# Attention pipeline of a hybrid layer: q/gate preparation and head finish emitted in smaller atoms

## The chip, the cores and the metric

The kernel runs on all 8 cores of one Trainium2 chip. Each core has half of one of four sequences and shares nothing with the others but the memory. The metric is the device time of the slowest core in microseconds (us).

## The reference

One decoder layer on x of 4 x 4096 x 2048. After an RMS norm, one projection (2048 to 7168) gives three parts for a convolution branch and q, k, v and a gate for an attention branch of 16 heads of 64. Attention is a mixture of three dilated causal windows; both branches are gated by SiLU, concatenated and projected out.

```
h = rms_norm(x, norm_g);  z = h @ w_in
a_val, a_glu, a_gate, q, k, v, b_gate = split(z)
y_a = conv_branch(a_val, a_glu) * silu(a_gate)
q, k = per-head rms_norm(q), rms_norm(k)
for (window, dilation) in ((128,1), (512,4), (2048,16)): o_p, lse_p = band_attention(q, k, v)
o = sum_p softmax_p(lse_p) * o_p
y_b = o * silu(b_gate)
out = x + concat(y_a, y_b) @ w_out
```

## The kernel before, in words

**Stages.** A core takes its rows in four blocks of 1024. Blocks 0 and 1 (the rows before its own half) only give k and v; blocks 2 and 3 run the whole layer: stage_hT, stage_kv, stage_conv, stage_attn, stage_out. The change touches stage_attn alone, which runs twice.

**Attention pipeline.** Eight head pairs (hp 0 to 7) of two heads each. A head has 16 groups of score work (4 of dilation 1, 4 of dilation 4, 8 of dilation 16), so a pair has 32, and the loop takes two groups an iteration (GP = 2): 16 iterations to a pair, here numbered 0 to 15. Iteration it emits, in this order: the scores S of its own two groups (emit_S, L870 and L873, 8 matmuls, four banks in rotation); the exponential (ACT, L886) and mask product (DVE, L888) of the groups of iteration it-1; the value products PV of it-2 (emit_PV, L902 and L905, 8 matmuls, two banks in rotation); the evacuations into acc of it-3 (ACT copy L812 for dilation 1, DVE adds L820 for dilation 4 and L830 for dilation 16); then one step of the preparation of the next pair; then what is due of the deferred finish. Each engine runs its instructions strictly in the order in which they are emitted, and waits for the others by semaphores.

**Preparation.** prep_gen(hp+1) is a Python generator. For each half of 512 positions it projects q (16 matmuls of 512 columns into bank 6, mm4, L717), squares and copies that bank on ACT (L723, L724), sums the squares over a head by a matmul with ones (L727), forms the norm by Ln and Exp on ACT and one DVE product (L729, L731, L732), projects the gate into the same bank 6 (16 matmuls), and evacuates it by Exp, Ln, Exp on ACT and a DVE product into sgb (L737 to L741). After the second half, ACT copies q into two permuted layouts (L749 to L753). The generator yields 17 times, and the loop takes an iteration, mostly four projections, with the evacuation of a projection at the end of the step that completes it. q and gate share bank 6, so a projection's first matmul waits until the one before has been read out.

**Finish.** When a head's last group has been added (iteration 10 for head 0, iteration 2 of the next pair for head 1), SP stores the row of denominators (d_s<-acc), reads it back broadcast to 64 partitions (dno<-d_s), and after head 1 also issues the k and v of pair hp+2 (load_kv: kTw<-kT_s and seven vt<-v_s). Four iterations later, finish_head_dve emits in one piece Ln and Exp of [64,1024] on ACT (L846, L847) and two DVE products of that size (L849, L851) into mixT.

**Weights** come through three buffers by POOL's queue, 512 columns at a time (2 MB); a load waits until the buffer's last matmul is done. In an attention stage the gate's second load waits for the q matmuls of pair 3, the first w_out load for that pair's gate matmuls, and two more w_out loads likewise for pair 7.

## Time and profile before

| what | us |
|---|---|
| median of the runs shown (2 runs, 2786.49 to 2831.72) | 2809.1 |
| the profiled execution itself | 2658.18 |
| its span on the slowest core (core 4; the others 2602.7 to 2652.0) | 2656.6 |
| busy in the span: PE, DVE, ACT | 1923.2, 1010.5, 976.0 |

All rows below are of that one profiled execution, on core 4. PE is the matmul engine, ACT the scalar engine, DVE the vector engine, SP the queue that issues most DMAs, POOL the one that issues the weight loads. An arrow names what ended the idle time before an instruction. Instruction names with L are lines of the kernel.

### The profile page before, as it was taken

How to read it: one execution, taken by the hardware profiler on the slowest of the kernel's cores; microseconds unless marked ns; L12 is line 12 of the kernel's file. 1: busy time of each engine (PE TensorE's matmuls, PEld its weight loads, DVE VectorE, ACT ScalarE, POOL GpSimd, SP SyncE). 2: the span in 40 equal slices, each digit the busy share in tenths (PEclk: the TensorE clock that was granted, in tenths of full speed). 3: DMA queues.
4: the chain of work that ended last, by engine and by line, in shares of the span. 5: the costliest groups of instructions: out<-in, count | busy, mean ns of one | idle time of the engine just before them, and what ended most of it. 6: DMA issues, size and time to landing. Idle time of an engine off the chain costs nothing.

```text
span 2656.6 us, 33085 instructions; the slowest of 8 cores (2602.7 to 2656.6 us)
## 1 busy us (share of the span) xinstructions
PE 1923.2 (72%) x11328; PEld 994.4 (37%) x11520; DVE 1010.5 (38%) x1413; ACT 976.0 (37%) x1663; POOL 56.9 (2%) x54
## 2 busy tenths in 40 slices
PE   0486387348899895887878932897998677578589
PEld 0332233323344342454545411343443244345444
DVE  0310310031077571455554113115775336456422
ACT  0430430143044541566663003313445156466400
POOL 0000000000000000000000000000000000000000
PEclk9998599669899998898986975998999889899689
DMA  8246436945504425335353883242442342632555
GB/s 150 99 80 118 132 64 105 185 110 91 96 1 64 64 32 86 81 76 108 87 93 77 171 195 117 56 78 58 64 64 32 55 91 73 111 69 73 94 119 171
DMA packets 250259, 245.05 MB, mean 92 GB/s; under 512 B 116048, under 2 KB 214736, under 8 KB 245488
## 3 DMA queue, kind: packets, MB, share of 16 engines
q0 software_dynamic: 101152, 104.86, 27.2%
q1 hardware_dynamic: 148944, 138.06, 18.7%
q8 instruction: 96, 1.57, 0.2%
q14 instruction: 67, 0.55, 0.1%
HBM read 313.94 MB, written 33.82 MB: 131 GB/s over the span
## 4 chain that ended last, share of the span: by engine, by line
PE 53%; DMA 19%; ACT 13%; DVE 7%; issue 6%; ACTq 0%; SPq 0%; DVEq 0%; POOLq 0%
PE PP L519 9%; PE PP L406 9%; PE PP L453 8%; PE PP L969 8%; PE PP L717 5%; DMA xt<-xe 5%; DMA vt<-v_s 5%; PE PP L565 4%; PE PP L902 2%; PE PP L653 2%; DMA d_s<-acc 2%; PE PP L870 2%; DMA v_s<-vnat 2%; ACT pt L886 2%; PE PP L905 2%
## 5 line engine op out<-in xcount | busy, mean ns | idle before, releaser
L406 PE MATMUL PP<-hT,wbuf 128*128 128x512 bf16 x1506 | 342.2, 385 | 12.1 <-DVE vnat L436 8.1
L717 PE MATMUL PP<-hT,wbuf 128*128 128x512 bf16 x956 | 267.5, 406 | 78.1 <-DMA wbuf<-w_in 33.8
L381 PE MATMUL PP<-ident,xn 128*128 128x128 bf16 x512 | 59.2, 309 | 306.2 <-DVE xn L372 196.8
L886 ACT ACTIVATE pt<-PP 128x256 bf16<-128x256 f32 (+1 forms) x512 | 217.9, 487 | 110.2 <-PE PP L873 101.8
L519 PE MATMUL PP<-hT,wbuf 128*128 128x512 bf16 x998 | 230.4, 389 | 35.3 <-DMA v_s<-vnat 25.5
L888 DVE TENSOR_TENSOR pt<-pt,mask 128x256 bf16<-128x256 bf16 (+1 forms) x512 | 169.6, 354 | 221.6 <-ACT pt L886 214.4
L969 PE MATMUL PP<-wbuf,mixT 128*128 128x512 bf16 x1002 | 227.7, 387 | 18.4 <-DVE mixT L851 12.7
L902 PE MATMUL PP<-pt,vt 128*65 128x128 bf16 x1024 | 167.0, 242 | 99.0 <-DVE acc L830 51.0
L406 PEld LDWEIGHTS PP<-hT,wbuf 128*128 128x128 bf16 x1536 | 151.8, 99 | 196.8 <-issue 21.1
L453 PE MATMUL PP<-wbuf,hT 128*128 128x512 bf16 x1004 | 220.8, 379 | 5.5 <-ACT kln L423 4.0
L381 PEld LDWEIGHTS PP<-ident,xn 128*128 128x128 bf16 x512 | 52.1, 144 | 313.3 <-issue 313.3
L902 PEld LDWEIGHTS PP<-pt,vt 128*65 128x65 bf16 x1024 | 120.0, 122 | 128.2 <-issue 117.4
L363 ACT ACTIVATE sq<-xt 128x2048 bf16<-128x2048 f32 x32 | 61.1, 1909 | 286.7 <-issue 165.2
L905 PE MATMUL PP<-pt,vt 128*65 128x128 bf16 x1024 | 163.6, 239 | 0.0
L519 PEld LDWEIGHTS PP<-hT,wbuf 128*128 128x128 bf16 x1024 | 101.7, 100 | 162.4 <-issue 47.4
L969 PEld LDWEIGHTS PP<-wbuf,mixT 128*128 128x128 bf16 x1024 | 101.8, 100 | 143.9 <-issue 28.9
L717 PEld LDWEIGHTS PP<-hT,wbuf 128*128 128x128 bf16 x1024 | 93.6, 102 | 159.5 <-issue 101.2
L453 PEld LDWEIGHTS PP<-wbuf,hT 128*128 128x128 bf16 x1024 | 99.9, 98 | 126.3 <-issue 6.4
L565 PE MATMUL PP<-ubf,wd 128*128 128x512 bf16 x602 | 136.5, 384 | 12.0 <-ACT wd L559 11.7
L426 DVE SCALAR_TENSOR_TENSOR kTo<-PP,qkg,kln 128x1024 bf16<-128x1024 f32 x32 | 41.1, 1284 | 264.5 <-ACT kln L425 264.5
L559 ACT ACTIVATE wd<-ident,convw 128x128 bf16<-128x128 bf16 x304 | 122.0, 401 | 28.0 <-ACT wd L559 1.9
L905 PEld LDWEIGHTS PP<-pt,vt 128*65 128x65 bf16 x1024 | 127.4, 125 | 0.0
(104 smaller groups left out, 2364.1 us busy)
## 6 DMA issues: line engine op xcount, KB each, us to landing
wbuf<-w_in POOLq DMA_DIRECT2D x40, 2048.0 KB, 21.2
xt<-xe SPq DMA_DIRECT2D x32, 1024.0 KB, 5.7
vt<-v_s SPq DMA_DIRECT2D x32, 520.0 KB, 4.6
wbuf<-w_out POOLq DMA_DIRECT2D x8, 2048.0 KB, 20.6
xr<-xe SPq DMA_DIRECT2D x64, 256.0 KB, 4.7
out<-ot SPq DMA_DIRECT2D x64, 256.0 KB, 3.6
kTw<-kT_s SPq DMA_DIRECT2D x16, 768.0 KB, 9.0
v_s<-vnat SPq DMA_DIRECT2D x4, 2080.0 KB, 12.2
```

What stands on the lines that cost most here:

```text
L381: P.pe(lambda e, b=b, c8=c8, c=c: e.transpose(out=bank_bf(b)[:, c8, :], in_=n_t[:, c * 128:(c + 1) * 128], identity=ident[:]), R=[n_r, con ...
L406: P.pe(lambda e, p=p, half=half, c=c: e.matmul(PP[p][:, half * 512:half * 512 + 512], lhsT=wb[:, c, j * 128:(j + 1) * 128], rhs=hT[:, c, h ...
L453: P.pe(lambda e, b=b, c=c, tt=tt, wb=wb: e.matmul(bank_ap(b), lhsT=hT[:, c, tt * 128:(tt + 1) * 128], rhs=wb[:, c, :], start=(c == 0), sto ...
L519: P.pe(lambda e, half=half, ck=ck: e.matmul(PP[p][:, half * 512:half * 512 + 512], lhsT=wb[:, ck, j * 128:(j + 1) * 128], rhs=hT[:, ck, ha ...
L559: P.act(lambda e, n_=n_, k=k, c=c, wd_t=wd_t: e.activation(out=wd_t[:, n_, :], in_=ident[:], func=AF.Copy, scale=convw[:, c, k:k + 1]), R= ...
L565: P.pe(lambda e, half=half, n_=n_, k=k, pc=pc, wd_t=wd_t, ub_t=ub_t: e.matmul(PP[pc][:, half * 512:half * 512 + 512], lhsT=wd_t[:, n_, :], ...
L717: P.pe(lambda e, c=c: e.matmul(bank_ap(BQ), lhsT=wb[:, c, j * 128:(j + 1) * 128], rhs=hT[:, c, half * 512:half * 512 + 512], start=(c == 0 ...
L886: P.act(lambda e: e.activation(out=v(p_t[:]), in_=v(bank_ap(sb)), func=AF.Exp, scale=0.125), R=[preg[sb]], W=[p_r])
L888: P.dve(lambda e: e.tensor_tensor(out=v(p_t[:]), in0=v(p_t[:]), in1=v(mask[:]), op=ALU.mult), R=[p_r, const_r], W=[p_r])
L902: P.pe(lambda e, oc=oc, base=base, vA=vA: e.matmul(bank_ap(ob)[0:65, oc:oc + QN], lhsT=v_t[:, vA, h, :], rhs=p_t[:, base:base + QN], start ...
L905: P.pe(lambda e, oc=oc, base=base, vB=vB: e.matmul(bank_ap(ob)[0:65, oc:oc + QN], lhsT=v_t[:, vB, h, :], rhs=p_t[:, base + QN:base + 2 * Q ...
L969: P.pe(lambda e, b=b, c=c, tt=tt, wb=wb: e.matmul(bank_ap(b), lhsT=mixT[:, c, tt * 128:(tt + 1) * 128], rhs=wb[:, c, :], start=(c == 0), s ...
```

## The change

The generator is cut into atoms of two projections or one ACT or DVE instruction, and the loop takes four atoms an iteration. The square and the copy, each instruction of the norm, the two permutes and each instruction of the gate's evacuation become atoms of their own; the norm's instructions alternate with the first gate projections. finish_head_dve becomes eight atoms of half the size ([64,512]), two due in each iteration from the third after the evacuation on. sgb gets a third buffer.

```diff
--- before.py
+++ after.py
@@ -665,7 +665,7 @@
         qTn = [A.arena(f"qTn{i}", [128, TB], BF16) for i in range(2)]
         q4b = [A.arena(f"q4b{i}", [128, 4, 256], BF16) for i in range(2)]
         q16b = [A.arena(f"q16b{i}", [128, 17, 64], BF16) for i in range(2)]
-        sgbb = [A.arena(f"sgb{i}", [128, TB], BF16) for i in range(2)]
+        sgbb = [A.arena(f"sgb{i}", [128, TB], BF16) for i in range(3)]
         qsq, qsq_r = A.arena("qsq", [128, 512], BF16)
         qraw, qraw_r = A.arena("qraw", [128, 512], F32)
         qln, qln_r = A.arena("qln", [128, 512], F32)
@@ -707,7 +707,7 @@
         def prep_gen(hp):
             i = hp % 2
             j = hp % 4
-            (qn_t, qn_r), (q4_t, q4_r), (q16_t, q16_r), (sg_t, sg_r) = qTn[i], q4b[i], q16b[i], sgbb[i]
+            (qn_t, qn_r), (q4_t, q4_r), (q16_t, q16_r), (sg_t, sg_r) = qTn[i], q4b[i], q16b[i], sgbb[hp % 3]
 
             half_box = [0]
 
@@ -745,38 +745,62 @@
             def g_comb(half):
                 pass
 
-            def permute():
+            def permute_a():
                 P.act(lambda e: e.copy(out=q4_t[:], in_=qn_t[:].rearrange("p (j r) -> p r j", r=4)),
                       R=[qn_r], W=[q4_r])
+
+            def permute_b():
                 P.act(lambda e: e.copy(out=q16_t[:, 0:16, :], in_=qn_t[:].rearrange("p (j r) -> p r j", r=16)),
                       R=[qn_r], W=[q16_r])
                 P.act(lambda e: e.copy(out=q16_t[:, 16:17, :], in_=qn_t[:, 0:64].rearrange("p (r j) -> p r j", r=1)),
                       R=[qn_r], W=[q16_r])
 
+            def mm2(kind, half, c0):
+                wb, w_r = get_w(kind, hp)
+                for c in range(c0, c0 + 2):
+                    P.pe(lambda e, c=c: e.matmul(bank_ap(BQ), lhsT=wb[:, c, j * 128:(j + 1) * 128],
+                                                 rhs=hT[:, c, half * 512:half * 512 + 512],
+                                                 start=(c == 0), stop=(c == 15)),
+                         R=[w_r] + hT_r[4 * half:4 * half + 4], W=[preg[BQ]])
+
             for half in range(2):
-                half_box[0] = half
-                for c0 in (0, 4, 8):
-                    mm4("q", half, c0)
+                hs_ = slice(half * 512, half * 512 + 512)
+                for c0 in range(0, 16, 2):
+                    mm2("q", half, c0)
                     yield
-                mm4("q", half, 12)
-                q_evac()
+                P.act(lambda e: e.activation(out=qsq[:], in_=bank_ap(BQ), func=AF.Square), R=[preg[BQ]], W=[qsq_r])
                 yield
-                q_norm(half)
+                P.act(lambda e: e.copy(out=qraw[:], in_=bank_ap(BQ)), R=[preg[BQ]], W=[qraw_r])
+                yield
+                side = [
+                    lambda: P.pe(lambda e: e.matmul(bank_ap(BN), lhsT=onesbd[:], rhs=qsq[:], start=True, stop=True),
+                                 R=[qsq_r, const_r], W=[preg[BN]]),
+                    lambda: P.act(lambda e: e.activation(out=qln[:], in_=bank_ap(BN), func=AF.Ln, bias=RMS_EPS,
+                                                         scale=1.0 / 64), R=[preg[BN]], W=[qln_r]),
+                    lambda: P.act(lambda e: e.activation(out=qln[:], in_=qln[:], func=AF.Exp, scale=-0.5),
+                                  R=[qln_r], W=[qln_r]),
+                    lambda hs_=hs_: P.dve(lambda e: e.scalar_tensor_tensor(
+                        out=qn_t[:, hs_], in0=qraw[:], scalar=qkg[:, 0:1], in1=qln[:], op0=ALU.mult, op1=ALU.mult),
+                        R=[qraw_r, qln_r, const_r], W=[qn_r]),
+                ]
                 if half == 1:
-                    g_comb(0)
-                mm4("bg", half, 0)
+                    side += [None, permute_a, permute_b]
+                for n_, c0 in enumerate(range(0, 16, 2)):
+                    mm2("bg", half, c0)
+                    yield
+                    if n_ < len(side) and side[n_] is not None:
+                        side[n_]()
+                        yield
+                P.act(lambda e: e.activation(out=bth[:], in_=bank_ap(BQ), func=AF.Exp, scale=-1.0),
+                      R=[preg[BQ]], W=[bth_r])
                 yield
-                mm4("bg", half, 4)
-                if half == 1:
-                    permute()
+                P.act(lambda e: e.activation(out=bth[:], in_=bth[:], func=AF.Ln, bias=1.0), R=[bth_r], W=[bth_r])
                 yield
-                mm4("bg", half, 8)
+                P.act(lambda e: e.activation(out=bth[:], in_=bth[:], func=AF.Exp, scale=-1.0), R=[bth_r], W=[bth_r])
                 yield
-                mm4("bg", half, 12)
-                g_evac()
+                P.dve(lambda e, hs_=hs_: e.tensor_tensor(out=sg_t[:, hs_], in0=bank_ap(BQ), in1=bth[:], op=ALU.mult),
+                      R=[preg[BQ], bth_r], W=[sg_r])
                 yield
-            g_comb(1)
-            yield
 
         def run_all(gen):
             for _ in gen:
@@ -839,18 +863,26 @@
             P.dma("sp", d_s[di], a_t[64:65, :], R=[a_r], W=[ds_r[di]])
             P.dma("sp", dno[0:64, :], d_s[di].partition_broadcast(64), R=[ds_r[di]], W=[dno_r])
 
-        def finish_head_dve(hp, h):
+        def finish_head_atoms(hp, h):
             a_t, a_r = acc[h]
             hb = 64 * h
-            sg_t, sg_r = sgbb[hp % 2]
-            P.act(lambda e: e.activation(out=dno[0:64, :], in_=dno[0:64, :], func=AF.Ln), R=[dno_r], W=[dno_r])
-            P.act(lambda e: e.activation(out=dno[0:64, :], in_=dno[0:64, :], func=AF.Exp, scale=-1.0),
-                  R=[dno_r], W=[dno_r])
-            P.dve(lambda e: e.tensor_tensor(out=dno[hb:hb + 64, :], in0=a_t[0:64, :], in1=dno[0:64, :], op=ALU.mult),
-                  R=[a_r, dno_r], W=[dno_r])
-            P.dve(lambda e: e.tensor_tensor(out=mixT[hb:hb + 64, 8 + hp, :], in0=dno[hb:hb + 64, :],
-                                            in1=sg_t[hb:hb + 64, :], op=ALU.mult),
-                  R=[dno_r, sg_r], W=[mix_r[8 + hp]])
+            sg_t, sg_r = sgbb[hp % 3]
+            atoms = []
+            for hf in range(2):
+                cs = slice(hf * 512, hf * 512 + 512)
+                atoms.append(lambda cs=cs: P.act(lambda e: e.activation(out=dno[0:64, cs], in_=dno[0:64, cs], func=AF.Ln),
+                                                 R=[dno_r], W=[dno_r]))
+                atoms.append(lambda cs=cs: P.act(lambda e: e.activation(out=dno[0:64, cs], in_=dno[0:64, cs], func=AF.Exp,
+                                                                        scale=-1.0), R=[dno_r], W=[dno_r]))
+            for hf in range(2):
+                cs = slice(hf * 512, hf * 512 + 512)
+                atoms.append(lambda cs=cs: P.dve(lambda e: e.tensor_tensor(
+                    out=dno[hb:hb + 64, cs], in0=a_t[0:64, cs], in1=dno[0:64, cs], op=ALU.mult),
+                    R=[a_r, dno_r], W=[dno_r]))
+                atoms.append(lambda cs=cs: P.dve(lambda e: e.tensor_tensor(
+                    out=mixT[hb:hb + 64, 8 + hp, cs], in0=dno[hb:hb + 64, cs], in1=sg_t[hb:hb + 64, cs], op=ALU.mult),
+                    R=[dno_r, sg_r], W=[mix_r[8 + hp]]))
+            return atoms
 
         def emit_S(G):
             hp, h, QN = G["hp"], G["h"], G["QN"]
@@ -914,7 +946,8 @@
             if G["fin"] is not None:
                 fhp, fh = G["fin"]
                 finish_head_dma(fhp, fh)
-                deferred.append((it + 4, lambda: finish_head_dve(fhp, fh)))
+                for k_, atom in enumerate(finish_head_atoms(fhp, fh)):
+                    deferred.append((it + 3 + k_ // 2, atom))
                 if fh == 1 and fhp + 2 < 8:
                     load_kv(fhp + 2)
 
@@ -940,7 +973,8 @@
                 if 0 <= gi < n:
                     emit_evac(groups[gi], it)
             if gen is not None:
-                next(gen, None)
+                for _ in range(4):
+                    next(gen, None)
             while deferred and deferred[0][0] <= it:
                 deferred.pop(0)[1]()
         for _, fn in deferred:
```

## Rows read from the trace of the kernel before

**Rows 1.** Windows, all engines: a stretch with preparation work, and the last head pair's. Columns: length, busy (x instructions) per engine, TensorE clock, DMA share, GB/s.

```profile
1238.00:1281.00 43.00, 32.64 (x301) 20.25 (x304) 25.53 (x52) 29.50 (x57) 0.00 (x0) 0.96 0.27 68
...
1388.00:1440.00 52.00, 37.08 (x286) 28.93 (x287) 32.09 (x61) 25.59 (x50) 0.00 (x0) 0.58 0.39 70
```

**Rows 2.** Timeline, SP and ACT: one loop of head finishes. Columns: start, duration, what.

```profile
1259.29 0.24 SPq L135 DMA_DIRECT2D d_s<-acc  x1
...
1262.16 21.35 SPq L135 DMA_DIRECT2D vt<-v_s  x7
1283.67 0.95 SPq L135 DMA_DIRECT2D d_s<-acc  x1
1287.42 0.48 SPq L135 DMA_DIRECT2D dno<-d_s  x1
...
1291.15 1.05 ACT L846 ACTIVATE dno<-dno 64x1024 f32<-64x1024 f32 x1
...
1302.56 0.25 SPq L135 DMA_DIRECT2D d_s<-acc  x1
```

**Rows 3.** Timeline, PE: one undisturbed iteration.

```profile
1259.50 1.03 PE L717 MATMUL PP<-hT,wbuf 128*128 128x512 bf16 x4
1260.46 0.24 PE L870 MATMUL PP<-q4b,kTw 64*128 64x128 bf16 x1
...
1261.50 1.03 PE L717 MATMUL PP<-hT,wbuf 128*128 128x512 bf16 x4
```

**Rows 4.** Groups by shape, 1061 to 1440 us. Columns: busy us, mean ns | idle before, releasers.

```profile
L902 PE MATMUL PP<-pt,vt 128*65 128x128 bf16 x512 | 84.7, 244 | 52.3 <-DVE acc L830 28.0 <-DVE acc L820 22.9 <-DVE pt L888 1.4
...
L886 ACT ACTIVATE pt<-PP 128x512 bf16<-128x512 f32 x128 | 69.7, 601 | 57.7 <-PE PP L873 52.4 <-DVE acc L830 2.9 <-DVE pt L888 2.3
...
L886 ACT ACTIVATE pt<-PP 128x256 bf16<-128x256 f32 x128 | 40.7, 372 | 3.2 <-PE PP L873 2.9
...
L820 DVE TENSOR_TENSOR acc<-PP,acc 65x512 f32<-65x512 f32 x32 | 34.5, 1078 | 0.8 <-PE PP L905 0.8
...
L851 DVE TENSOR_TENSOR mixT<-dno,sgb 64x1024 bf16<-64x1024 f32 x16 | 19.5, 1220 | 1.7
...
L751 ACT COPY q16b<-qTn 128x1024 bf16<-128x1024 bf16 x7 | 14.3, 2044 | 0.0
...
L749 ACT COPY q4b<-qTn 128x1024 bf16<-128x1024 bf16 x7 | 7.7, 1102 | 2.8 <-DVE qTn L732 2.8
```

**Rows 5.** Timeline, PE, ACT and DVE: bank 6 handed from gate to the next projection.

```profile
1271.50 0.81 PE L717 MATMUL PP<-hT,wbuf 128*128 128x512 bf16 x3
...
1272.41 0.60 ACT L737 ACTIVATE bth<-PP 128x512 f32<-128x512 f32 x1 [2.36 <-PE PP L717]
...
1274.62 0.69 DVE L741 TENSOR_TENSOR sgb<-PP,bth 128x512 bf16<-128x512 f32 x1 [0.96 <-ACT bth L740]
...
1275.57 0.59 PE L717 MATMUL PP<-hT,wbuf 128*128 128x512 bf16 x2 [1.15 <-DVE pt L888]
```

**Rows 6.** Windows of 1 us, columns as in rows 1.

```profile
1296.00:1297.00 1.00, 0.00 (x0) 0.00 (x0) 1.00 (x4) 1.00 (x4) 0.00 (x0) 1.00 0.00 0
...
1298.00:1299.00 1.00, 0.88 (x3) 0.29 (x2) 1.00 (x4) 0.00 (x0) 0.00 (x0) 0.50 0.00 0
```

**Rows 7.** Timeline, PE: one step of four projections at the low clock.

```profile
1066.53 1.89 PE L717 MATMUL PP<-hT,wbuf 128*128 128x512 bf16 x4
```

**Rows 8.** Timeline, POOL, SP and ACT: weight loads beside a finish, both blocks.

```profile
1188.99 1.14 POOL L135 DMA_DIRECT2D wbuf<-w_in  x1 [167.80 <-PE PP L873]
...
1199.31 1.06 ACT L846 ACTIVATE dno<-dno 64x1024 f32<-64x1024 f32 x1 [2.17 <-DMA dno<-d_s]
...
2266.29 1.14 POOL L135 DMA_DIRECT2D wbuf<-w_in  x1 [162.85 <-PE PP L873]
...
2267.50 7.56 SPq L135 DMA_DIRECT2D d_s<-acc  x1
...
2295.37 1.06 ACT L846 ACTIVATE dno<-dno 64x1024 f32<-64x1024 f32 x1 [20.94 <-DMA dno<-d_s]
```

## Prediction

> **What bounds the kernel now.** I read the windows by stage first, then the timeline of one head pair, engine by engine, then the groups with their waits. The change lies wholly in the two attention stages, and there in the periods of one head pair (16 iterations). Two stores of denominators for head 1 in succession stand 43.27 us apart [rows 2]; I take that as the period before. In it ACT is busy for 29.5 of 43 us, PE for 32.6, at a clock of 0.96 [rows 1]: neither is full, so what counts is who waits for whom.
>
> An undisturbed iteration lasts 2.00 us: four projections 0.96 (from their start to the next scores), scores and PV 1.04 [rows 3]. Sixteen of these would be 32.0; the other 11 us are waits. The largest by name are PE's, before PV, on DVE's additions into acc (28.0 and 22.9 us in one stage [rows 4]); what delays those additions is ACT and DVE work that comes in lumps. The second kind is the hand-over of bank 6: from the last gate matmul (1271.50 + 0.81 = 1272.31) to the next projection at 1275.57 is 3.26 us, in which Exp, Ln, Exp and the product run [rows 5]. The third is the finish: its load waits behind 21.35 us of vt issues on SP, so that head 0's dno is issued 28.13 us after head 1's store, and its Ln starts 31.86 us after it [rows 2].
>
> **The change, part by part.** Counting atoms gives 26 for half 0 and 28 for half 1, 54 in all. At four an iteration they are used up in iteration 13; iterations 14 and 15 get none. So the work is cut finer but comes earlier, and matmuls come in clumps. Projections per iteration: 8, 8, 2, 4, 6, 4 (gate of half 0 complete in iteration 5), then 4, 8, 4, 4, 4, 6, 2 and none in 13 to 15. Before it was four in each. I follow the chain that sets the period, from the start of iteration 0.
>
> *A, iterations 0 to 5, PE sets it.* Six scores and PV at 1.04 make 6.2; 32 projections at 0.24 make 7.7; the ones matmul 0.2; and the wait for square and copy beyond the scores and PV that cover it about 0.3. Sum 14.4. The norm's instructions now stand behind exponentials that are ready, and DVE's product no longer holds up the masks: cost nothing, the cover is PE's own matmuls.
>
> *B, hand-over of bank 6 in iterations 5 and 6.* The three gate instructions took 2.2 us from first start to product (1272.41 to 1274.62 [rows 5]), 0.73 each. Now the four atoms of iteration 5 end with Exp and Ln; behind them on ACT come the first two finish atoms of head 1 (Ln and Exp, half size), then iteration 6's two exponentials, and only then the last gate Exp. A half-size finish instruction has no row; half of 1.05 [rows 2] is 0.53 and a full 128 x 512 one is 0.60 [rows 5], 0.7 with its gap, which I take, as the nearer in shape. Two gate steps 1.4, two finish atoms 1.4, a pair of exponentials about 0.63 (two of 0.37 [rows 4] overlap less than fully): 3.4. On DVE two masks (0.5), the 1.08 addition into acc [rows 4] and the product of 0.69 [rows 5] still follow: 5.7 in all, against 3.26 before. PE's projection waits for it, and behind it in PE's queue stand the scores of iteration 7, for which ACT and DVE then wait too. Bounds: 3.3 (as now) to 6.4.
>
> *C, iterations 6 to 8, PE.* Sixteen projections 3.8 and two scores and PV 2.1: 5.9.
>
> *D, iterations 8 to 14, ACT without a gap.* Square and copy 1.2; four pairs of large exponentials at 1.08 (two of 0.60 overlap) and three of small at 0.63: 6.2; two copies into acc 1.0; the norm's Ln and Exp 1.4; permutes 1.10, 2.04 [rows 4] and a small one, 3.3; the gate's three 2.1; four finish atoms 2.8. Sum 18.0. PE has only some 20 projections to set against it, 2 of them after iteration 11, and scores need the exponentials of two iterations back.
>
> A to D make 44.0, and about 0.3 for PV behind a late addition: 44.3 at full clock, 1.0 above the present 43.27. The removed lumps (an ACT piece of two times 1.05 and a DVE piece of two times 1.22 [rows 2, 4]) are thus won back in A and lost in B.
>
> *The clock.* When PE ran dry behind ACT and DVE (0.00 busy at 1296), the granted clock went from 1.00 to 0.50 by 1298 and the projections there ran slowly [rows 6]; with scores and PV alone, in the pair without preparation, it stands at 0.58 on average [rows 1]. 0.50 is 1.2 of 2.4 GHz. Four projections took 1.89 us at that level [rows 7] and 1.03 at the other [rows 3]: 0.215 lost on each. The wait in B leaves PE without a projection for almost 6 us; iterations 12 to 15 hold two in some 12 us, and then eight come at once. I count 4 to 8 slow ones after B (0.9 to 1.7; I take 1.2), and eight after D with slow scores (1.2 to 3.4; 2.1). The period is then 47.6, 4.3 more than now; the one cold stretch that the period has now is in the 43.27. Bounds on the difference: -2 (below) to +7.
>
> *The loads.* The gate's second load and two later ones are released by the last q matmul of half 1, which moves from iteration 11 to 8, to before head 0's store. Where such a load was issued 1.2 us ahead of that store, ACT waited 20.94 us for dno; in the other block, with the load at 1188.99, it waited 2.17 [rows 8]. There are four such periods. Since the longer period asks for dno later, I take +5 in all, with bounds of -20 and +38. The Trainium skill ("DMA: Bandwidth & Descriptors", section on queues, rings and completion order) has each DMA engine alternate between queues packet by packet; by that rule a store of 4 KB hardly suffers from another queue's weights, and the sum would hold 0 here. The row with 20.94 us speaks against it, and the row decides.
>
> *The rest.* The pair without preparation has its two finishes in pieces: between 0 and 2.4 us won, I take 2 a stage, 4. At the end of a stage nothing hides the finish: four ACT atoms at 0.7 for two of 1.05, four DVE ones at 0.65 for two of 1.22, 0.9 a stage, 1.8. The third sgb buffer removes no wait that shows, 0. On SP and POOL no issue is added.
>
> Sum: 14 periods x 4.3 = 60.2; two of them without head 1's finish, -2.8; -4 + 1.8 + 5. That is +60. The profiled execution would go from 2658.2 to 2718. The runs shown lie 151 us above it, with a median of 2809.1; I add the 60 there: 2869. A measurement of this kernel tells about 2% (56 us) from no change.
>
> **The rivals.**
> 1. *The lumps were the bound, and splitting them pays.* For it: the 50.9 us of waits on additions [rows 4]. The place is iteration 6: it decides in favour if the projection there waits no longer than 3.3 us, as now. But then dno becomes late: from head 1's store to head 0's Ln is not less than 28.1 plus its landing, and from there to the next store it is 11.4 now [rows 2]; with the Ln one iteration earlier that loop is about 41.3. So at most 2 us a period: 14 x 2 = 28, 2781. A wait on SP's queue takes the place of those on DVE.
> 2. *Clumps cost, but the clock stays.* Half-idle stretches may hold it at full speed, as most of the present ones do (0.96 [rows 1]). Then 14 x 1.0 and 1 for the rest: 15, 2824.
> 3. *The earlier loads hit head 0's store in both blocks.* For it: rows 8. Against it: ACT is later too. Two light cases become heavy, 2 x 18.8 = 38 in place of 5, on top of the forecast: 2902.
>
> **How the numbers follow.** Forecast 0.48, with an own range of 2834 to 2900 and seven tenths of it beyond 2%; rival 1 0.16, half of that faster by over 2% if vt issues shrink too; rival 2 0.22; rival 3 0.14. Slower 0.34 + 0.14 = 0.48; same 0.14 + 0.22 + 0.08 = 0.44; faster 0.08. The range reaches above rival 3, to 2925, and down past rival 1: one execution of the present kernel ran 151 us below the median, and one like it would end near 2718, so the low end is 2715.
>
> **What would show it.** Right: a period of 46 to 49 us between head 1's stores; in iteration 6 a wait of 4 to 6 us before a projection, ended by the gate product; ACT without gaps from iteration 8 to 14; granted clock of a full window near 0.8 rather than 0.96; the waits of PV on additions much smaller in iterations 0 to 5. Wrong: periods under 43, or projections of iteration 0 at full clock (then rival 2), or Ln of head 0 waiting for dno in every period (rival 1).

## The result, and the profile after

The changed kernel took 2697.88 us (median of 11 runs), the kernel before 2670.44 us (median of 10, the two shown beforehand among them). Some executions of both were disturbed (before: 2749.8 us and more, with the two of the median 2809.1 on which the forecast of 2869 stood; after: 2781.0 and more), and the ratio compares the others alone: 1.0133, 95% interval 1.0102 to 1.0164, so 1.3% slower, some 35 us. In the profiled execution the span goes from 2656.6 us (core 4) to 2711.1 (core 1), the slowest core each time; over all eight cores the mean of the spans goes from 2641.4 to 2669.4, up 28.0.

The page of the kernel after (the span, busy time, the granted clock by slices, and two groups: busy, mean ns | idle before):

```profile
span 2711.1 us, 33463 instructions; the slowest of 8 cores (2624.7 to 2711.1 us)
...
PE 2011.1 (74%) x11520; PEld 1028.2 (38%) x11520; DVE 1024.4 (38%) x1477; ACT 980.0 (36%) x1727; POOL 56.9 (2%) x54
...
PEclk9987598559899998887885995898999988788789
...
L761 PE MATMUL PP<-hT,wbuf 128*128 128x512 bf16 x1024 | 303.4, 434 | 116.4 <-ACT pt L918 61.0
...
L934 PE MATMUL PP<-pt,vt 128*65 128x128 bf16 x1024 | 176.1, 251 | 29.7 <-DVE acc L844 22.5
```

and the same two groups of the page of before:

```profile
L717 PE MATMUL PP<-hT,wbuf 128*128 128x512 bf16 x956 | 267.5, 406 | 78.1 <-DMA wbuf<-w_in 33.8
...
L902 PE MATMUL PP<-pt,vt 128*65 128x128 bf16 x1024 | 167.0, 242 | 99.0 <-DVE acc L830 51.0
```

PE's idle time ahead of PV, nearly all of it put down to additions, fell from 99.0 to 29.7 us (each page is of its own slowest core), as the finer cut meant. But much of the waiting only moved: the projections (now L761) wait 116.4 us in place of 78.1, 61.0 of it for the exponentials (L918), the scores 83.8 in place of 63.0, and each projection is slower (434 ns in place of 406). The next view is the timeline of core 4 after, one hand-over of bank 6 between two stores of head 1:

```profile
1244.82 0.24 SPq L135 DMA_DIRECT2D d_s<-acc  x1
...
1252.82 0.81 PE L761 MATMUL PP<-hT,wbuf 128*128 128x512 bf16 x3
...
1253.73 0.60 ACT L794 ACTIVATE bth<-PP 128x512 f32<-128x512 f32 x1 [2.99 <-PE PP L761]
...
1254.95 0.61 ACT L873 ACTIVATE dno<-dno 64x512 f32<-64x512 f32 x1
1255.66 0.63 ACT L875 ACTIVATE dno<-dno 64x512 f32<-64x512 f32 x1
1256.19 0.63 ACT L918 ACTIVATE pt<-PP 128x256 bf16<-128x256 f32 x2
...
1256.72 0.62 ACT L799 ACTIVATE bth<-bth 128x512 f32<-128x512 f32 x1
...
1258.11 0.67 DVE L801 TENSOR_TENSOR sgb<-PP,bth 128x512 bf16<-128x512 f32 x1
1259.04 1.86 PE L761 MATMUL PP<-hT,wbuf 128*128 128x512 bf16 x4 [4.20 <-ACT pt L918]
...
1292.80 0.24 SPq L135 DMA_DIRECT2D d_s<-acc  x1
```

From the end of the gate's last matmul (1252.82 + 0.81) to the next projection are 5.41 us, where [rows 5] gave 3.26: two finish atoms (L873, L875) and a pair of exponentials (L918) stand between the gate's second and third step. The profile names an exponential as what ended the projection's wait; the gate's product, which frees the bank, ends at 1258.78, just ahead of it. The four projections behind the wait take 1.86 us, not 1.03. The windows of that period (length, busy of PE, PEld, DVE, ACT, POOL, clock, DMA share, GB/s) show what the clock does:

```profile
1253.00:1259.00 6.00, 1.84 (x19) 1.15 (x17) 2.18 (x5) 5.00 (x11) 0.00 (x0) 0.96 0.18 33
1259.00:1265.00 6.00, 5.96 (x26) 3.01 (x27) 4.82 (x10) 0.88 (x3) 0.00 (x0) 0.50 0.24 37
1265.00:1271.00 6.00, 5.74 (x52) 3.17 (x50) 1.40 (x4) 2.98 (x6) 0.00 (x0) 0.97 0.69 140
1271.00:1277.00 6.00, 5.71 (x55) 3.65 (x57) 3.64 (x9) 6.00 (x11) 0.00 (x0) 1.00 0.35 84
1277.00:1283.00 6.00, 3.00 (x38) 2.57 (x37) 2.89 (x7) 5.67 (x12) 0.00 (x0) 0.95 0.00 1
1283.00:1287.00 4.00, 3.32 (x28) 2.67 (x27) 3.67 (x9) 2.78 (x7) 0.00 (x0) 0.50 0.00 0
```

PE is busy 1.84 of 6 us in the hand-over, and then works at 0.50 (1.2 of 2.4 GHz) for six; ACT runs almost without a gap from 1271 to 1283 (11.67 of 12), PE has 3.00 of 6 at the end of it, and is at 0.50 again.

**Periods on all cores.** For the rest I take, from SP's timeline of every core and both attention stages, the time between successive stores of head 1 (16 lists of seven periods a kernel, p0 to p6, one profiled execution each). These are means over cores, while the ratio goes by the slowest core, so the two need not go in step. "Clean" is the mean of p0, p3 and p4, where no weights load; "load" is p1 + p5, in which weights do; "stage" runs from the first store of head 0 to the last of head 1. The kernel before that ran beside them took 2665 us with the e runs, 2661 with f and 2675 with g (means of the executions that the ratios use), so ratios of different letters are comparable only to about half a per cent.

| kernel | ratio to before [95%] | clean | load | stage |
|---|---|---|---|---|
| before | 1 | 45.0 | 103.8 | 344.5 |
| after | 1.0133 [1.0102, 1.0164] | 48.0 | 110.9 | 353.3 |
| e1_finish_only | 1.0134 [1.0100, 1.0169] | 48.4 | 110.0 | 368.4 |
| e2_generator_only | 1.0144 [1.0108, 1.0180] | 47.6 | 120.5 | 364.2 |
| e3_even | 1.0110 [1.0063, 1.0158] | 49.3 | 107.4 | 362.9 |
| e4_finish_plus4 | 1.0102 [1.0075, 1.0129] | 46.0 | 119.8 | 352.7 |
| f1_before_two_banks | 0.9947 [0.9920, 0.9974] | 43.1 | 109.3 | 338.0 |
| f2_after_two_banks | 1.0060 [1.0029, 1.0091] | 44.4 | 126.9 | 354.4 |
| f3_loads_after_store | 1.0009 [0.9971, 1.0048] | 47.7 | 94.9 | 344.8 |
| f4_split_kv | 1.0144 [1.0088, 1.0201] | 47.8 | 111.9 | 363.1 |
| g1_before_banks_loads | 0.9794 [0.9760, 0.9829] | 43.1 | 89.3 | 331.5 |
| g2_after_banks_loads | 0.9843 [0.9781, 0.9905] | 44.5 | 91.7 | 334.8 |
| g3_before_loads | 0.9860 [0.9827, 0.9892] | 45.3 | 94.1 | 342.1 |
| g4_after_filled | 1.0069 [1.0035, 1.0104] | 45.3 | 121.0 | 352.4 |

Before has two kinds of clean period, 28 of 48 near 43.3 us and 20 near 47.4; after has one (47.3 to 51.5; without four on cores 2 and 3, in which the granted clock also stands at 0.81 for a time, the mean is 47.9). In windows of 3 us the two kinds differ without exception: in the 28 short periods the granted clock stays at 1.00 through the first hand-over, in the 20 long ones it falls behind it, to 0.50 to 0.65. In after it falls there in all 48. Over the clean periods its mean is 0.93 before and 0.85 after. Core 4, on which the forecast read its 43.27, had the short kind in every clean period of both stages; core 0 had the long kind in four of six. Its windows of 1 us behind one hand-over, and the projections there:

```profile
1262.00:1263.00 1.00, 0.61 (x8) 0.48 (x8) 0.18 (x1) 0.91 (x3) 0.00 (x0) 1.00 0.23 12
1263.00:1264.00 1.00, 0.00 (x0) 0.00 (x0) 0.85 (x3) 1.00 (x4) 0.00 (x0) 0.78 0.46 86
1264.00:1265.00 1.00, 0.81 (x3) 0.29 (x4) 1.00 (x5) 0.49 (x2) 0.00 (x0) 0.50 0.01 2
```

```profile
1264.19 1.86 PE L717 MATMUL PP<-hT,wbuf 128*128 128x512 bf16 x4 [1.25 <-DVE pt L888]
```

and core 4 of before at the hand-over of [rows 5]:

```profile
1273.00:1274.00 1.00, 0.19 (x4) 0.22 (x5) 0.66 (x2) 0.82 (x3) 0.00 (x0) 1.00 0.02 2
1274.00:1275.00 1.00, 0.42 (x8) 0.26 (x5) 0.38 (x1) 1.00 (x4) 0.00 (x0) 1.00 0.11 19
1275.00:1276.00 1.00, 0.43 (x2) 0.23 (x3) 1.00 (x4) 0.97 (x2) 0.00 (x0) 1.00 0.38 81
```

The waits are alike in length (1.25 and 1.15 us by name; 3.35 and 3.26 from the gate's last matmul to the next projection), yet core 0 falls to 0.50 and core 4 stays at 1.00. I read this as a kernel that stood close to the fall, which some periods took; why just these was not tested. After the change every period has it.

### The profile page after: what moved, and what is told of

Its sections match the earlier page's. It is cut to its first block, busy times and chain, and to the rows that moved or that the text cites. A ratio compares the mean times of both kernels' runs of the same rounds, so it can differ in the third digit from the quotient of the medians.

```text
span 2711.1 us, 33463 instructions; the slowest of 8 cores (2624.7 to 2711.1 us)
## 1 busy us (share of the span) xinstructions
PE 2011.1 (74%) x11520; PEld 1028.2 (38%) x11520; DVE 1024.4 (38%) x1477; ACT 980.0 (36%) x1727; POOL 56.9 (2%) x54
## 4 chain that ended last, share of the span: by engine, by line
PE 54%; DMA 20%; ACT 12%; DVE 8%; issue 6%; SPq 0%; ACTq 0%; DVEq 0%; POOLq 0%
PE PP L406 9%; PE PP L453 9%; PE PP L519 9%; PE PP L761 7%; PE PP L565 4%; DMA xt<-xe 4%; PE PP L1003 4%; DMA xr<-xe 4%; DMA d_s<-acc 2%; PE PP L934 2%; DMA wbuf<-w_in 2%; PE PP L902 2%; PE PP L653 2%; DMA vt<-v_s 2%; DMA v_s<-vnat 2%
## 5 line engine op out<-in xcount | busy, mean ns | idle before, releaser
L761 PE MATMUL PP<-hT,wbuf 128*128 128x512 bf16 x1024 | 303.4, 434 | 116.4 <-ACT pt L918 61.0
L406 PE MATMUL PP<-hT,wbuf 128*128 128x512 bf16 x1536 | 351.9, 391 | 9.3 <-DVE vnat L436 9.3
L918 ACT ACTIVATE pt<-PP 128x256 bf16<-128x256 f32 (+1 forms) x512 | 221.8, 487 | 113.5 <-PE PP L905 76.5
L519 PE MATMUL PP<-hT,wbuf 128*128 128x512 bf16 x1024 | 233.5, 391 | 32.4 <-DMA v_s<-vnat 24.3
L453 PE MATMUL PP<-wbuf,hT 128*128 128x512 bf16 x1024 | 240.2, 401 | 4.5 <-ACT kln L423 4.0
L406 PEld LDWEIGHTS PP<-hT,wbuf 128*128 128x128 bf16 x1536 | 153.2, 100 | 202.1 <-issue 38.3
L934 PE MATMUL PP<-pt,vt 128*65 128x128 bf16 x1024 | 176.1, 251 | 29.7 <-DVE acc L844 22.5
L761 PEld LDWEIGHTS PP<-hT,wbuf 128*128 128x128 bf16 x1024 | 102.5, 109 | 232.8 <-issue 179.6
L937 PE MATMUL PP<-pt,vt 128*65 128x128 bf16 x1024 | 172.8, 247 | 0.0
L519 PEld LDWEIGHTS PP<-hT,wbuf 128*128 128x128 bf16 x1024 | 102.2, 100 | 161.8 <-issue 47.5
L902 PE MATMUL PP<-q16b,kTw 64*128 64x128 bf16 x512 | 96.7, 261 | 83.8 <-ACT pt L918 83.8
L934 PEld LDWEIGHTS PP<-pt,vt 128*65 128x65 bf16 x1024 | 125.1, 127 | 60.4 <-issue 47.8
L426 DVE SCALAR_TENSOR_TENSOR kTo<-PP,qkg,kln 128x1024 bf16<-128x1024 f32 x32 | 41.1, 1283 | 271.6 <-ACT kln L425 271.6
L937 PEld LDWEIGHTS PP<-pt,vt 128*65 128x65 bf16 x1024 | 133.1, 130 | 0.0
## 6 DMA issues: line engine op xcount, KB each, us to landing
wbuf<-w_in POOLq DMA_DIRECT2D x40, 2048.0 KB, 19.1
```

What stands on the lines that cost most here:

```text
L406: P.pe(lambda e, p=p, half=half, c=c: e.matmul(PP[p][:, half * 512:half * 512 + 512], lhsT=wb[:, c, j * 128:(j + 1) * 128], rhs=hT[:, c, h ...
L453: P.pe(lambda e, b=b, c=c, tt=tt, wb=wb: e.matmul(bank_ap(b), lhsT=hT[:, c, tt * 128:(tt + 1) * 128], rhs=wb[:, c, :], start=(c == 0), sto ...
L519: P.pe(lambda e, half=half, ck=ck: e.matmul(PP[p][:, half * 512:half * 512 + 512], lhsT=wb[:, ck, j * 128:(j + 1) * 128], rhs=hT[:, ck, ha ...
L761: P.pe(lambda e, c=c: e.matmul(bank_ap(BQ), lhsT=wb[:, c, j * 128:(j + 1) * 128], rhs=hT[:, c, half * 512:half * 512 + 512], start=(c == 0 ...
L902: P.pe(lambda e, base=base, rhs=rhs, kA0=kA0, ks=ks: e.matmul(bank_ap(sb)[:, base:base + QN], lhsT=k_t[hb:hb + 64, sl(kA0, 128, ks)], rhs=rhs,
L918: P.act(lambda e: e.activation(out=v(p_t[:]), in_=v(bank_ap(sb)), func=AF.Exp, scale=0.125), R=[preg[sb]], W=[p_r])
```

## The experiments

**The parts alone.** e1 is the kernel before with the split finish and the third sgb buffer, e2 the kernel after with the finish in one piece. Of the edits, here and below, only the lines that matter are shown, and "..." in them is left out.

```diff
 e1, on before:
-                deferred.append((it + 4, lambda: finish_head_dve(fhp, fh)))
+                for k_, atom in enumerate(finish_head_atoms(fhp, fh)):
+                    deferred.append((it + 3 + k_ // 2, atom))
 e2, on after: these lines the other way round
```

> The old preparation (one step an iteration) with the new finish in eight half-size atoms and the third sgb buffer. Theory A (the loss is the hand-over of bank 6 behind the finish, and the slow clock after it): the steps of four projections stay, so PE is never without projections for long; periods of 43 to 45 us with few of 47.5, ratio to before 0.985 to 1.00. Rival B (the split finish itself is the loss, 0.2 us of fixed cost on each of 8 more ACT and DVE instructions and a wait for dno one iteration earlier): periods of 46 or more, ratio 1.005 to 1.015.

> The new preparation (four atoms an iteration) with the old finish in one piece, four iterations after the evacuation. Theory A: the finish now stands behind the gate's last Exp in iteration 6, so the hand-over is about 4 us instead of 5.4, but the finish lumps ACT at its end: periods of 45 to 47.5, ratio 1.00 to 1.01. Rival C (the clumped projections alone are the loss, whatever the finish does): periods of 47.5 to 48.5 as in the changed kernel, ratio 1.01 to 1.02.

Measured: clean periods of 48.4 and 47.6, ratios 1.0134 and 1.0144. On the slowest core each part alone costs what both cost together; by the mean stage it costs more (368.4 and 364.2 against 353.3: e2 has heavier load periods, e1 a longer first pair, p2 and last pair). For e2 that is what rival C said. The shorter periods that theory A expected of e1 did not come. Rival B's numbers did, but not its price: ACT is busy 10.2 us more in the whole kernel (986.2 for 976.0), 0.6 a pair, and head 0's Ln waits for dno in 4 of 48 clean periods, 0.7 us at most. The windows of e1 on core 4, at one hand-over:

```profile
1339.00:1340.00 1.00, 0.00 (x0) 0.00 (x0) 0.15 (x1) 0.91 (x4) 0.00 (x0) 1.00 0.00 0
1340.00:1341.00 1.00, 0.20 (x1) 0.13 (x2) 0.97 (x2) 1.00 (x4) 0.00 (x0) 1.00 0.45 98
1341.00:1342.00 1.00, 1.00 (x4) 0.29 (x2) 0.90 (x2) 0.27 (x1) 0.00 (x0) 0.51 0.10 19
```

The hand-over is as long as before (3.18 us from the gate's last matmul to the next projection), but PE's idle time now comes in one piece, and the clock falls as on core 0 above. It does so in 42 of e1's 48 clean periods, against 20 in before. That is not the whole of e1, for the six others are as long (47.5 to 48.4): from head 0's Ln to the next store e1 takes 15.1 us and before 11.2, of which one iteration, some 2 us, is only the earlier place of the Ln. What holds it back there was not looked into.

**Spread evenly, or the finish one iteration later.**

```diff
 e3, on after:
-                for _ in range(4):
+                ii = it % IT_HP
+                for _ in range(54 * (ii + 1) // 16 - 54 * ii // 16):
 e4, on after:
-                    deferred.append((it + 3 + k_ // 2, atom))
+                    deferred.append((it + 4 + k_ // 2, atom))
```

> The changed kernel with its 54 atoms spread evenly over the 16 iterations (3 or 4 each) instead of four each until they run out. Rival C: iterations 14 and 15 get projections again and the clumps of eight become six, so the slow stretch at the period's end shrinks: periods of 44 to 46, ratio 0.99 to 1.005. Theory A: the hand-over stays between ACT's other work; half of the loss remains: periods of 45.5 to 47, ratio 1.00 to 1.01.

> The changed kernel with the finish atoms due from the fourth iteration on, not the third, so that no finish instruction stands ahead of the gate's last Exp. Theory A: the wait before the next projection falls from 5.4 to about 4.0 us, some periods keep the clock there, periods of 45 to 47, ratio 1.00 to 1.01. Rival C: the wait falls but the slow stretches stay two a period, periods of 47 to 48, ratio 1.01 to 1.02.

e3: 49.3, longer and not shorter, which neither theory expected. Its timeline on core 4 has a stretch of slow projections (the clock is low, "cold" below) in both halves, one behind each hand-over, though no iteration is without work (four projections at full clock take 1.03 us, so six some 1.5):

```profile
1204.85 2.72 PE L761 MATMUL PP<-hT,wbuf 128*128 128x512 bf16 x6 [0.88 <-ACT pt L918]
...
1226.81 0.68 PE L761 MATMUL PP<-hT,wbuf 128*128 128x512 bf16 x2 [3.19 <-DVE sgb L801]
...
1229.24 2.13 PE L761 MATMUL PP<-hT,wbuf 128*128 128x512 bf16 x6
```

e4: 46.0, so two finish atoms between the gate's steps are worth 2.0 us of the clean period. No period kept the clock, as theory A had expected of some: it falls twice in all 48. And the load periods grew by 8.9, so the ratio hardly moved.

**Without the hand-over.** Gate projections go to bank 7, the ones matmul and its Ln to bank 6; the same in both kernels.

```diff
 f1 on before, f2 on after:
+                bk = BQ if kind == "q" else BN
-                    P.pe(lambda e, c=c: e.matmul(bank_ap(BQ), ...
+                    P.pe(lambda e, c=c: e.matmul(bank_ap(bk), ...
 q_norm: BN becomes BQ; gate's Exp and product: BQ becomes BN
```

> The kernel before with the gate projected into bank 7 and the norm's sum of squares into bank 6 (so q and gate no longer share a bank, and a projection need not wait until the one before has been read out). Theory A (the hand-over wait lets the clock fall, and a period has one or two slow stretches by it): the stretch after the hand-over in iteration 8 goes, no more periods of 47.5, clean periods 40 to 43.3, ratio 0.975 to 0.99. Rival D (the slow stretches come from ACT's and DVE's lumps alone, which starve PE of scores anyway): periods stay split between 43 and 47.5, ratio 0.995 to 1.005.

> The changed kernel with the same exchange of banks. Theory A: the 5.4 us wait in iteration 6 and the slow projections behind it go (about 2.5 of wait against the row of before and 1.2 to 2.5 of clock); clean periods 43 to 45, ratio to before 0.98 to 1.00. Rival D: PE takes its projections earlier but starves later; periods 46.5 to 48, ratio 1.00 to 1.015.

f1: 43.1, with 43 of 48 clean periods under 45: the long kind all but vanishes, and the clock falls behind the first hand-over in none of the 48. f2: 44.4, 3.6 less than after; but there the clock still falls twice a period in 47 of 48, with a mean of 0.86 over the clean periods (after 0.85), so that the 3.6 are mostly the wait itself. Core 4 of f1, timeline of the gate's evacuation and a whole period as a window:

```profile
1256.78 1.03 PE L718 MATMUL PP<-hT,wbuf 128*128 128x512 bf16 x4
1257.91 0.60 ACT L738 ACTIVATE bth<-PP 128x512 f32<-128x512 f32 x1 [2.35 <-PE PP L718]
...
1259.71 1.03 PE L718 MATMUL PP<-hT,wbuf 128*128 128x512 bf16 x4
1260.12 0.69 DVE L742 TENSOR_TENSOR sgb<-PP,bth 128x512 bf16<-128x512 f32 x1 [0.99 <-ACT bth L741]
```

```profile
1245.00:1286.00 41.00, 33.25 (x320) 20.59 (x319) 25.35 (x52) 29.49 (x58) 0.00 (x0) 1.00 0.32 77
```

The next projection starts before the gate's product, and the clock stays at 1.00. This period lasts 41.3 us; the shortest clean periods of f1 and g1 are 41.2. That rival 1 worked out 41.3 for SP's loop of finishes is chance, for it did so with the Ln one iteration earlier, and f1 leaves the Ln where it was. Still the loop is near: head 0's Ln waits for dno in 34 of f1's clean periods (1.2 us on average) and in 3 of before's, though not in the period shown. In both f1 and f2, load periods took much of the gain back (5.5 us a stage more in f1 than in before, 16.0 more in f2 than in after).

**The loads.** The gate's second load and one of the later w_out loads are made to wait until head 0's store has landed (f3 on after, g3 on before; g1 is f1 with it, g2 is f2 with it); f4 moves the two large vt loads behind head 0's finish.

```diff
 f3, g3, g1, g2:
-        P.dma("pool", dst[:], ..., W=[wreg[i]])
+        P.dma("pool", dst[:], ..., R=list(after), W=[wreg[i]])
-                wts[key] = load_w(w_in[:, c0:c0 + 512])
+                wts[key] = load_w(..., after=[ds_r[1]] if key == ("bg", 1) else ())
-            wb, w_r = load_w(w_out[:, cb * 512:cb * 512 + 512])
+            wb, w_r = load_w(..., after=[ds_r[1]] if cb == 1 else ())
 f4:
+                if fh == 0 and 1 <= fhp and fhp + 1 < 8:
+                    load_kv(fhp + 1, 1)        # vt 21:37 and 37:53
```

> The changed kernel with the gate's second weight load and the second w_out load held back until head 0's store of denominators (pairs 2 and 6) has landed. Theory E (the loads, released three iterations earlier, run into the store and cost what the periods do not): the two load periods of a stage, 110.9 us together in the changed kernel, fall to 100 to 104; ratio to before 1.00 to 1.008. Rival (the loads only collide with whatever comes next, the reading back or the k and v loads): they stay within 3 us of 110.9, ratio 1.01 to 1.015.

> The changed kernel with the k and v load of a pair in two parts: k and the first five v loads after head 1's finish as now, the two large v loads after head 0's finish eight iterations later, so that head 0's store does not stand behind them on SP. Theory E': what holds the store back beside a weight load is the queue of v loads ahead of it; the load periods fall to 98 to 104 together, clean periods stay at 47.8; ratio to before 0.995 to 1.008. Rival: the store is held by the weight load itself; no change in the load periods, ratio 1.01 to 1.015.

f3: load periods 94.9, 16.0 less than after, and the ratio is 1.0009: with this alone the changed kernel is no slower than before on its slowest core. By the mean of the cores it is still 20 us slower (2653.6 against 2633.1), its clean periods being 47.7. Some of the 16 comes back in p2 and p6 (3 to 5 us each). f4: 111.9, no gain, and p2 and p6 grew too (52.8 and 35.5): on core 1 head 0's Ln waits only 4.72 us for dno, but the vt moved behind that finish then take 25.70 us to issue, and head 1's store has to stand behind them, as it does in all 32 load periods of f4 (it is issued 0.15 or 0.16 us after the last vt):

```profile
1183.72 0.24 SPq L135 DMA_DIRECT2D d_s<-acc  x1
1187.89 0.47 SPq L135 DMA_DIRECT2D dno<-d_s  x1
1188.46 25.70 SPq L135 DMA_DIRECT2D vt<-v_s  x2
1214.31 1.08 SPq L135 DMA_DIRECT2D d_s<-acc  x1
```

Two timelines of after tell the cases apart, core 1 (p1 of 67.6 us) and core 0 (50.9):

```profile
1187.90 27.52 SPq L135 DMA_DIRECT2D vt<-v_s  x7
...
1208.89 1.14 POOL L135 DMA_DIRECT2D wbuf<-w_in  x1 [166.93 <-PE PP L905]
...
1215.58 8.13 SPq L135 DMA_DIRECT2D d_s<-acc  x1
...
1240.39 0.63 ACT L873 ACTIVATE dno<-dno 64x512 f32<-64x512 f32 x1 [19.27 <-DMA dno<-d_s]
```

```profile
1174.11 21.24 SPq L135 DMA_DIRECT2D vt<-v_s  x7
...
1195.14 1.14 POOL L135 DMA_DIRECT2D wbuf<-w_in  x1 [163.48 <-PE PP L905]
...
1199.56 0.24 SPq L135 DMA_DIRECT2D d_s<-acc  x1
...
1210.30 0.63 ACT L873 ACTIVATE dno<-dno 64x512 f32<-64x512 f32 x1 [2.93 <-DMA dno<-d_s]
```

On core 1 the weights are issued while SP is still issuing vt: these finish late, the store behind them takes 8.13 us to issue, and ACT waits 19.27 us. On core 0 vt is all but through. All 32 load periods of after divide so: the load is issued 22.8 to 23.8 us after head 1's store; where the last vt had been issued by 24.1 the period is 48 to 54 us (20 of them), where it came at 24.8 or later 61 to 71 (12). By itself this does not say which is the cause, since the load also delays the vt that it meets. In before 17 of these loads came at 27.2 to 28.2 and 15 at 23.6 to 24.7, and all eight periods of over 55 us are among the latter. On core 1 of f3 the load waits its turn:

```profile
1179.75 0.24 SPq L135 DMA_DIRECT2D d_s<-acc  x1
1181.07 0.48 SPq L135 DMA_DIRECT2D dno<-d_s  x1
...
1181.67 1.14 POOL L135 DMA_DIRECT2D wbuf<-w_in  x1 [174.06 <-DMA d_s<-acc]
```

f4 parts the two. In its 32 load periods the load comes 4.2 to 4.6 us ahead of head 0's store, as in after, but no large vt stands ahead of the store: it takes 0.24 us to issue and the reading back follows 4.1 to 6.3 us after it. Without the load (f3) it follows after 1.3 to 1.5 us in 20 of 32; with load and vt, in the 12 heavy periods of after, after 13.3 to 21.2 us in eleven (in the twelfth the store itself is issued only 47.0 us into the period). So the load alone costs the store some 3 us, and the long wait needs vt ahead of it in SP's own queue.

> The kernel before with both remedies: gate in bank 7, and the two weight loads held back until head 0's store has landed. Theory A and E together: clean periods 42 to 43 as with the banks alone, load periods down from 109 to about 92 to 96 together, 13 to 17 us a stage: ratio to before 0.975 to 0.985. Rival (with a shorter period the store comes late anyway, since SP is still issuing v loads): load periods above 102, ratio 0.985 to 0.995.

> The changed kernel with both remedies. Theory A and E: clean periods 44.4, load periods from 126.9 to 94 to 100 together, some of it given back in the periods behind them; ratio to before 0.98 to 0.992. Rival (clumps and the slow stretch at the period's end leave it behind the old preparation whatever the hand-over): above the ratio of the kernel before with the same remedies by 0.005 to 0.01; both can hold.

> The kernel before with only the loads held back, the control for the same edit in the changed kernel. Theory E (the change's loss in the load periods comes from moving the loads from just behind the store to ahead of it): here there is less to win, load periods from 103.8 to 92 to 98 together, ratio 0.985 to 0.997. Rival (the loads cost the kernel before as much): 15 us a stage won as in the changed kernel, ratio 0.985 to 0.99.

g3: load periods 9.7 shorter even in before, 1.4% faster on the slowest core and 0.6% by the mean of the cores, its clean periods still of both kinds (25 of 48 under 45). g1 is 2.1% faster than before (1.2% by the mean) and the best of all, g2 1.6% (0.8%): with hand-over and loads mended in both, the old cut is ahead, by 1.4 us a clean period (44.5 less 43.1).

**The clock.** g4 adds four matmuls an iteration, whose result is never read, to iterations 12 to 15 of the kernel after, which hold few projections or none.

```diff
 g4, on after:
+                if it % IT_HP >= 12:
+                    for _ in range(4):
+                        P.pe(lambda e: e.matmul(bank_ap(BN), lhsT=onesf[:], rhs=hT[:, 0, 0:512], ...
```

> The changed kernel with four projections' worth of idle matmuls (512 columns into bank 7, never read) in each of iterations 12 to 15; it does more work than needed. Theory A (the empty iterations at the period's end let the clock fall, and the eight projections after them run slowly): the added matmuls fit beside ACT's work, iteration 0 runs at full clock, clean periods fall from 48.0 to 45 to 46.5. Rival (clock is not what the end of the period costs): periods of 48 to 50.

More work, shorter periods: 45.3 in place of 48.0. The second fall of the clock is gone in all 48 clean periods, the first is still there. Windows of core 4, one period long, after and then g4, show the granted clock at 0.86 and 0.96 (means over all clean periods 0.85 and 0.94):

```profile
1245.00:1293.00 48.00, 39.01 (x324) 24.11 (x328) 26.68 (x56) 30.22 (x62) 0.00 (x0) 0.86 0.28 65
```

```profile
1245.00:1290.00 45.00, 38.74 (x340) 23.23 (x339) 26.50 (x56) 29.98 (x61) 0.00 (x0) 0.96 0.33 77
```

Here too the load periods took back most of it (121.0). Faster clean periods bring more heavy load periods because they bring the load earlier behind head 1's store: at 22.8 to 23.8 us in after (12 of 32 periods over 55 us), 22.0 to 23.8 in g4 (23), 21.1 to 22.7 in e4 (29), 19.1 to 19.9 in f2 (all 32); in f1 at 23.0 to 24.5 (19, eight in before). That g1 and g2, with the load held back, keep the gain shows that the order of load and store is what has to be right.

## Why the prediction was right or wrong

The kinds of cost were right, the total was wrong: +60 forecast, some 35 measured, and the time stood on a base of 2809.1 where the runs beside it have 2670.4. So 2697.88 lies below 2715, the low end of the forecast's range, and the difference within the 2% of "same", which had 0.44.

**Right.** The period after is 47.9 us on core 4 (p0, p3 and p4: 47.5 to 48.4), forecast 47.6; the hand-over B 5.41, forecast 5.7; the clock of a window of one period 0.86, forecast "near 0.8"; ACT without a gap in D (16.8 us, forecast 18.0); slow projections after B and at the start of the period; waits on additions much smaller.

**The step that failed in the difference: "I take that as the period before" (43.27).** It came from one core, and "the one cold stretch that the period has now is in the 43.27" was not true of the others. (That one stretch, at the period's end, costs little: 19 short periods with it last 43.4 us on average, nine without it 43.1.) Over eight cores the clean period of before is 45.0, as 20 of 48 had a second cold stretch behind the hand-over. So the difference is 3.0 a clean period, not 4.3. The forecast also counted p2, behind the loads, as a clean period; before has 48.1 there and after 47.5. All terms, by stage, from the means over cores:

| term | forecast | measured |
|---|---|---|
| first pair (start to head 1's first store; 4.3 − 1.4) | +2.9 | +0.8 |
| three clean periods | +12.9 | +9.1 |
| p2, after the loads | +4.3 | −0.6 |
| two load periods (2 × 4.3 + 2.5) | +11.1 | +7.1 |
| last pair | −2.0 | −3.0 |
| tail | +0.9 | +1.4 |

The measured column comes to 14.8 a stage, 29.5 in two, where the mean span grew by 28.0; the forecast's to 30.1 and 60. (The first pair's +0.8 is 4.5 more from the first load of k to head 0's store and 3.7 less from there to head 1's.) The slowest core has more, +54.5 in the profiled executions, as heavy load periods fall on some cores only: core 1, the slowest after, has three of its four over 60 us, core 4 none.

**The loads.** "I take +5 in all": the load moved ahead of the store as forecast, and ended heavy 12 times in 32; measured in load periods less the difference of clean ones, 7.1 − 2 × 3.0 = +1.1 a stage, 2 in all, so that the term was small as forecast, but only because before already had heavy ones (eight of 32 over 55 us). Rival 3 falls in the mean, since most cases stayed light, though core 1 shows it in three of its four. What the forecast did not see is how much lay there in both kernels: 16.0 us a stage by f3, 9.7 by g3, more than the whole change. The Trainium skill's rule ("DMA: Bandwidth & Descriptors", section on queues, rings and completion order) that engines alternate between queues packet by packet would have the store hardly suffer, and f4 agrees for the store by itself (0.24 us of issue, read back 4.1 to 6.3 us later). The forecast took its row with 20.94 us to speak against that rule, but there too vt was still being issued when the load came (until 2267.35, the load at 2266.29). What the load delays is vt, and with it the store behind vt in the same queue.

**The clock term.** Forecast 1.2 behind B and 2.1 behind D. Filling D (g4) gave back 2.8, near the forecast. The fall behind B was not measured by itself: f2's 3.6 are mostly the wait, and in before the periods with that fall are 4.1 us longer than those without (47.4 and 43.3), so that 1.2 may have been too little. Rival 2 (the clock stays) falls: the windows show 0.50 twice a period, and g4's extra matmuls shorten it.

**Rival 1** (the lumps were the bound) falls for the change as made, and for the finish alone (e1). Of its own limit, the wait for dno on SP, f1 shows a beginning (34 of 48 clean periods), once hand-over and clock are out of the way.

**The base.** In the time itself the step that failed is "I add the 60 there", to a median of two runs that other runs do not repeat: 2869 against 2697.88, of which the 60 in place of some 30 is the smaller part. The profiled execution, 2658.2 beforehand, was the better base, and the forecast from it (2718) is 20 us above the median measured.

## What to carry to other kernels

Before a period is taken as a base, read the same stretch on all cores: one program can run it in two lengths. A wait for a shared buffer is removed by a second buffer (here by giving gate and norm each other's bank) and not by cutting the work around it finer, which here lengthened the hand-over (after) or left PE's idle time in one piece (e1). Whenever an edit releases a transfer earlier, look for what is then under way beside it and for the small transfer that stands behind that in the same queue; holding the large load back until the small transfer has landed was enough here.

## What the runs showed of the hardware

- Two lengths of one period, 43.3 and 47.4 us, on cores that run the same program on the same chip, told apart by the granted clock behind one hand-over of some 3.3 us (1.00 in all 28 short periods, down to 0.50 to 0.65 in all 20 long ones).
- Removing waits can cost: in e1 PE's idle time ahead of PV fell from 99.0 to 64.7 us (the pages), that ahead of the scores rose from 63.0 to 83.0, and the clean periods grew from 45.0 to 48.4 us; at one hand-over PE is 0.00 busy in a window of 1 us and the clock is at 0.51 two windows later.
- Matmuls that nobody reads made a period 2.8 us shorter (48.0 to 45.3), with a mean granted clock of 0.94 in place of 0.85.
- At the low level PE can be fully busy and stay there: 5.96 of 6.00 us at 0.50 (1259 to 1265, after).
- A small store behind seven strided loads (vt) in SP's queue, with a 2 MB weight load issued on POOL's while the last of them was under way, was read back 13.3 to 21.2 us after its start; with the load but no vt ahead of it 4.1 to 6.3; mostly 1.3 to 1.5 with neither.
